# A streaming-encoder layer on 8 cores: the LN2 preparation of the next group placed inside the FFN1 loop, and both modulations done by ScalarE out of PSUM

## What was changed

`s1_tr`, run for all 64 blocks, no longer scales on VectorE (into a float32 tile) and shifts on GpSimd: eight ScalarE activations, one for each 128 columns, do both from PSUM, and are one scheduled operation. `ln2uT` is split into `ln2_a` (load, statistics, normalised xn2) and `ln2_b` (transposes and modulation, whose eight activations also become one scheduled operation). For the next group the four parts are called behind pieces 2, 6, 8 and 12 of the FFN1 loop, and no longer between FFN1 and FFN2. The load of a block is issued in its `ln2_a`.

```diff
                     S.op("pe", tr, reads=[Txn[b % 2], Tid], writes=[TpT])
                     u_ = uT[b % 2]
-                    S.op("dve", lambda e: e.tensor_tensor(utmp[:], pT[:], modc[:, 1, :].unsqueeze(2).to_broadcast([128, 8, 128]), ALU.mult),
-                         reads=[TpT, Tmodc], writes=[Tutmp])
-                    S.op("pool", lambda e: e.tensor_tensor(u_[:], utmp[:], modc[:, 0, :].unsqueeze(2).to_broadcast([128, 8, 128]), ALU.add),
-                         reads=[Tmodc, Tutmp], writes=[TuT[b % 2]])
+
+                    def ev(e):
+                        for k in range(8):
+                            i = e.activation(u_[:, k, :], pT[:, k, :], AF.Identity, bias=modc[:, 0, k:k + 1], scale=modc[:, 1, k:k + 1])
+                        return i
+                    S.op("act", ev, reads=[TpT, Tmodc], writes=[TuT[b % 2]])
...
+                def ln2_a(g, j):
+                    gp = g % 2
+                    blk = g * GRP + j
+                    src = x1g[gp][:, j, :]
+                    Tsrc = Tx1g[gp][j]
+                    S.dma("sp", src, x1d[blk], reads=[Tx1d[blk]], writes=[Tsrc])
...
+                    S.op("act", lambda e: e.activation(rsC[:, 0:1], mvC[:, 1:2], AF.Ln, bias=EPS), reads=[TmvC], writes=[TrsC])
+                    S.op("act", lambda e: e.activation(rsC[:, 0:1], rsC[:, 0:1], AF.Exp, scale=-0.5), reads=[TrsC], writes=[TrsC])
...
+                    S.op("act", lambda e: e.activation(xn2[:], src, AF.Identity, bias=rsC[:, 1:2], scale=rsC[:, 0:1]),
+                         reads=[Tsrc, TrsC], writes=[Txn2])
+
+                def ln2_b(g, j):
...
+                    S.op("pe", tr, reads=[Txn2, Tid], writes=[TpT])
+
+                    def ev(e):
+                        for k in range(8):
+                            i = e.activation(u2T[gp][:, k, j * 128:(j + 1) * 128], pT[:, k, :], AF.Identity,
+                                             bias=modc[:, 2, k:k + 1], scale=modc[:, 3, k:k + 1])
+                        return i
+                    S.op("act", ev, reads=[TpT, Tmodc], writes=[Tu2T[gp]])
+
                 def ln2uT(g):
...
                     for j in range(GRP):
...
+                        ln2_a(g, j)
+                        ln2_b(g, j)
...
                         S.op("pool", lambda e, rr=rr, jj=jj: e.tensor_tensor(hT2[:, jj, :], rr[:], rr[:], ALU.mult), reads=[Trr], writes=[ThT])
+                        if g + 1 < NG:
+                            if jj == 2:
+                                ln2_a(g + 1, 0)
+                            elif jj == 6:
+                                ln2_b(g + 1, 0)
+                            elif jj == 8:
+                                ln2_a(g + 1, 1)
+                            elif jj == 12:
+                                ln2_b(g + 1, 1)
                     ck(12)
-                    if g + 1 < NG:
-                        ln2uT(g + 1)
```

More of the change, by code:

```diff
@@ L828, in build_nc, with f @@
                 fb = [(pS, TpS), (pO, TpO), (pU, TpU), (pG, TpG)]
+                def ln2_a(g, j):
[4 more added lines that the diff above has]
+                    S.dma("sp", src, x1d[blk], reads=[Tx1d[blk]], writes=[Tsrc])
+                    def f(e):
+                        e.bn_stats(stC[:, 0, :], src[:, 0:512])
+                        return e.bn_stats(stC[:, 1, :], src[:, 512:1024])
+                    S.op("dve", f, reads=[Tsrc], writes=[TstC])
+                    S.op("dve", lambda e: e.bn_aggr(mvC[:], stC[:].rearrange("p a b -> p (a b)")), reads=[TstC], writes=[TmvC])
+                    S.op("act", lambda e: e.activation(rsC[:, 0:1], mvC[:, 1:2], AF.Ln, bias=EPS), reads=[TmvC], writes=[TrsC])
+                    S.op("act", lambda e: e.activation(rsC[:, 0:1], rsC[:, 0:1], AF.Exp, scale=-0.5), reads=[TrsC], writes=[TrsC])
+                    S.op("dve", lambda e: e.scalar_tensor_tensor(rsC[:, 1:2], mvC[:, 0:1], -1.0, rsC[:, 0:1], ALU.mult, ALU.mult),
+                         reads=[TmvC, TrsC], writes=[TrsC])
+                    S.op("act", lambda e: e.activation(xn2[:], src, AF.Identity, bias=rsC[:, 1:2], scale=rsC[:, 0:1]),
+                         reads=[Tsrc, TrsC], writes=[Txn2])
@@ new lines, in ln2_b, with tr @@
+                def ln2_b(g, j):
+                    gp = g % 2
+                    def tr(e):
+                        for k in range(8):
+                            i = e.transpose(pT[:, k, :], xn2[:, k * 128:(k + 1) * 128], identb[:])
+                        return i
+                    S.op("pe", tr, reads=[Txn2, Tid], writes=[TpT])
+                    def ev(e):
+                        for k in range(8):
+                            i = e.activation(u2T[gp][:, k, j * 128:(j + 1) * 128], pT[:, k, :], AF.Identity,
+                                             bias=modc[:, 2, k:k + 1], scale=modc[:, 3, k:k + 1])
+                        return i
+                    S.op("act", ev, reads=[TpT, Tmodc], writes=[Tu2T[gp]])
@@ L830, in ln2uT @@
                 def ln2uT(g):
-                    gp = g % 2
                     for j in range(GRP):
[L833 to L860, removed]
```

## The program it belongs to

```python
def reference(x, c, ...):                       # x (2, 8192, 1024) float32, one layer
    mod = silu(c) @ w_ada + b_ada
    shift1, scale1, gate1, shift2, scale2, gate2 = split(mod, 6)
    u = layer_norm(x) * (1 + scale1) + shift1
    m = token_mixer(u)          # u @ w_in, retention heads and GLA heads over the sequence, @ w_out
    x = layer_norm(ALPHA * x + gate1 * m, ln1_w, ln1_b)
    u2 = layer_norm(x) * (1 + scale2) + shift2
    f = square(relu(u2 @ w_ff1)) @ w_ff2        # 1024 -> 4096 -> 1024
    return layer_norm(ALPHA * x + gate2 * f, ln2_w, ln2_b)
```

## Where the time went without the edit

| what | value |
|---|---|
| time, median of 2 runs | 1961.86 us (1956.17 to 1967.55) |
| the profiled execution's own time | 1965.32 us |
| span of its slowest core | 1964.3 us |
| busy: PE / DVE / ACT / POOL | 75% / 47% / 34% / 42% |
| 250 to 770 us (pre blocks), busy of 520 us: PE / DVE / ACT / POOL | 459.05 / 442.34 / 240.38 / 216.53 us |
| 790 to 1290 us (main blocks), busy of 500 us: PE / DVE / ACT / POOL | 370.06 / 343.96 / 213.54 / 371.57 us |
| 1470 to 1964 us (FFN), busy of 494 us: PE / DVE / ACT / POOL | 400.06 / 82.61 / 150.15 / 181.22 us |
| FFN, PE idle before the LN2 transposes until xn was written (6 groups) | 60.3 us |

### Profiler output for the unedited kernel

The page is one execution under the profiler, slowest core; times in us unless marked ns, Lnnn a source line. Parts: engine busy times, 40 slices in busy tenths (PEclk is TensorE's granted clock), DMA queues, the critical chain, the costliest instruction groups (busy, mean ns, idle before and its releaser), DMA issues.

```text
span 1964.3 us, 27852 instructions; the slowest of 8 cores (1948.1 to 1964.3 us)
## 1 busy us (share of the span) xinstructions
PE 1469.8 (75%) x9240; PEld 859.6 (44%) x9240; DVE 928.0 (47%) x1811; ACT 666.0 (34%) x1225; POOL 833.0 (42%) x722
## 2 busy tenths in 40 slices
PE   0389688888888888777777777720687797797796
PEld 0133254444455445444444444410545554564563
DVE  0001288888888886767666676620011121121111
ACT  0000144444444445444444444412313323423421
POOL 0000134344444445768676777640322532442442
PEclk9977699999999999899898888855898998898898
DMA  9855211121211110011010100029910110110000
GB/s 174 194 172 210 65 52 61 56 64 52 64 54 63 56 61 29 25 36 36 24 48 25 48 25 35 12 50 196 169 46 13 44 43 1 44 43 12 33 23 22
DMA packets 46390, 121.59 MB, mean 62 GB/s; under 512 B 3469, under 2 KB 11678, under 8 KB 45226
## 3 DMA queue, kind: packets, MB, share of 16 engines
q1 hardware_dynamic: 38874, 93.54, 14.5%
q0 software_dynamic: 7376, 26.28, 8.2%
HBM read 129.31 MB, written 16.78 MB: 74 GB/s over the span
## 4 chain that ended last, share of the span: by engine, by line
PE 47%; DVE 20%; DMA 9%; POOL 9%; issue 9%; ACT 4%; another core or an unknown queue 1%; DVEq 0%; POOLq 0%; SPq 0%; ACTq 0%
PE pAB L396 15%; PE pAB L892 12%; POOL uT L387 5%; DMA wst<-w_ada 5%; PE pAB L244 3%; DVE S L538 3%; DVE utmp L385 3%; PE pU L875 2%; PE pG L875 2%; DVE R L518 2%; PE pS L875 2%; PE pO L875 2%; DMA x1g<-x1d 2%; DMA rowbc<-rows 1%
## 5 line engine op out<-in xcount | busy, mean ns | idle before, releaser
L396 PE MATMUL pAB<-w_in_bf,uT 128*128 128x512 bf16 x1920 | 481.4, 399 | 55.8 <-DVE x1o L727 24.1
L396 PEld LDWEIGHTS pAB<-w_in_bf,uT 128*128 128x128 bf16 x1920 | 184.8, 103 | 285.7 <-issue 118.6
L892 PE MATMUL pAB<-w_bf,hT 128*128 128x512 bf16 x1024 | 234.8, 394 | 9.2 <-DMA w_bf<-w_ff 7.0
L387 POOL TENSOR_TENSOR uT<-utmp,modc 128x1024 bf16<-128x1024 f32 x64 | 133.6, 2088 | 206.1 <-DVE utmp L385 198.3
L881 POOL TENSOR_TENSOR hT<-rl 128x512 bf16<-128x512 f32 x128 | 133.0, 1039 | 111.2 <-ACT rl L880 96.2
L244 PE MATMUL pAB<-wst,sB 128*128 128x512 f32 x192 | 109.2, 734 | 87.2 <-DMA wst<-b_ada 87.2
L914 POOL TENSOR_TENSOR ob<-ob,rowbc 128x1024 f32<-128x1024 f32 x16 | 37.6, 2350 | 320.0 <-ACT ob L912 320.0
L892 PEld LDWEIGHTS pAB<-w_bf,hT 128*128 128x128 bf16 x1024 | 103.2, 101 | 138.0 <-issue 26.1
L896 DVE TENSOR_TENSOR x2p<-pAB,gate_bc 128x512 f32<-128x512 f32 x32 | 22.1, 691 | 239.0 <-PE pAB L892 239.0
L344 DVE TENSOR_TENSOR t<-kf,rt 128x256 f32<-128x256 f32 x64 | 123.8, 1935 | 0.0
L244 PEld LDWEIGHTS pAB<-wst,sB 128*128 128x128 f32 x192 | 43.6, 233 | 151.5 <-issue 151.5
(11 more groups left out here) (181 smaller groups left out, 2970.2 us busy)
## 6 DMA issues: line engine op xcount, KB each, us to landing
wst<-w_ada SPq DMA_DIRECT2D x12, 2048.0 KB
xt<-xp SPq DMA_DIRECT2D x48, 512.0 KB, 3.8
w_bf<-w_ff POOLq DMA_DIRECT2D x2, 8192.0 KB, 87.9
xt<-xm SPq DMA_DIRECT2D x16, 512.0 KB, 4.0
x1d<-x1o SPq DMA_DIRECT2D x16, 512.0 KB, 2.9
x1g<-x1d SPq DMA_DIRECT2D x16, 512.0 KB, 4.9
out<-ob SPq DMA_DIRECT2D x16, 512.0 KB, 2.6
w_in_bf<-w_in POOLq DMA_DIRECT2D x1, 7200.0 KB, 57.7
```

The lines of the kernel that those rows point to most:

```text
L387: S.op("pool", lambda e: e.tensor_tensor(u_[:], utmp[:], modc[:, 0, :].unsqueeze(2).to_broadcast([128, 8, 128]), ALU.add), reads=[Tmodc, T ...
L396: i = e.matmul(bank[:, 0:ncols], lhsT=uT[b % 2][:, k, :], rhs=w_in_bf[:, k, c0:c0 + ncols], start=(k == 0), stop=(k == 7))
L892: ii = e.matmul(bank, lhsT=hT[:, k, j * 128:(j + 1) * 128], rhs=w2_bf[:, k, c * 512:(c + 1) * 512], start=(k == 0), stop=(k == 31))
```

## Expected

Three stages were added separately: early blocks limited by a nearly full TensorE, last blocks by VectorE's chain, FFN by TensorE's waits. 1962 + 5 - 18 - 10 = 1939 us; it predicted 1938 us, range 1906 to 1968 us.

## On the chip

New time over old: 0.9611, so faster.

The changed kernel takes 1886.04 us (median) against 1959.28 us before; the ratio is 0.9611, 95% interval 0.9588 to 0.9635. That is 3.9% faster, well outside the predicted range of 1906 to 1968 us. Some executions of either kernel ran several per cent slower at a lower granted clock; ratios compare the fast ones alone, and 1961.86 us in the table ahead was the median of the first two executions.

What follows compares the result with a forecast made beforehand.

Steps and rivals of the forecast that it cites:

- the early blocks: First 48 blocks, 10.7 us each, TensorE nearly full: +0.1 us per block, about +5 us in all, uncertain by 25.
- the FFN: Seven groups: TensorE's 8.6 us preparation wait vanishes but is largely given back; -1.5 us a group, -10 us.
- the main blocks: Last 16 blocks, carried by VectorE's chain: scaling and some GpSimd contention go, 1.1 us a block, -18 us.
- The freed time: Early blocks: TensorE's 0.97 us wait for xn before the transposes should go.
- ScalarE's price: Early blocks: eight activations, 3.2 us as one group, precede the glrT copy, making glrT 1.1 us late.
- the removed wait: FFN: 8.6 us of TensorE waiting per group vanishes, but some 5 us returns at the transposes of piece 6.
- The way to a slower kernel: Activations keep 4.33 us when grouped: early blocks lose 1.2 us each, FFN groups about 1 us; about 2010 us.

## Afterwards

### Why the prediction was wrong: the early blocks were mis-sized

It forecast 1938 us; 1886 us was measured.

**Main cause.** The gain comes from the blocks' modulation, not from the FFN: with the modulation alone changed, the kernel took 1886.34 us (0.961 of the time before). Two ways of nearly the same length had set the time of an early block. One is the way of uT: VectorE updates R and S and then scales (1.22 us), GpSimd shifts (2.15 us), TensorE projects, and its state matmuls release the next update of R. The other is VectorE's own order: scaling, rotary, layer-norm statistics, then xn, which releases the transposes. On this second way GpSimd's shift held a VectorE multiply of two SBUF operands that takes 0.42 us by itself, and stretched it to 2.12 us; another GpSimd operation stretched the last of the statistics from 0.16 to 0.60 us. The profile's chain before ran along the first way, and the second was 0.24 us a block shorter where they met. The change shortened both: uT goes through ScalarE, and VectorE's order lost 1.22 us of scaling and 1.70 and 0.44 us of such holding in every early block. These blocks became 51.9 us shorter in sum, the main blocks 25.5 us.

The experiments lengthened VectorE's order again and left uT with ScalarE. With a useless GpSimd operation of the old size put back, 48 us of the roughly 73 us were lost again, with the multiply at 2.12 us; with a useless VectorE multiply alone put back, 18 us; with both, all of it (1975.19 us, 1.0055 of the time before). So the load on VectorE and GpSimd is by itself enough to hold the old time, and the larger part is GpSimd's. That the way of uT had to become shorter as well is read from the chain and not shown by a run: no run relieved VectorE and left uT on its old way.

The Trainium skill, page "SBUF — State Buffer", section "Who interferes with whom", says that a VectorE instruction with two SBUF inputs contends with a GpSimd instruction that reads SBUF, that the port pair the two share is an exclusive lock, and that the order of issue decides who blocks. By that rule the trace agrees: the multiply started 0.31 us behind the GpSimd operation, and took 2.12 us beside it and 0.42 us without.

**The early blocks, forecast +5 us, measured -51.9.** This is the step that failed. The direction of each term was right, the sizes were not: the forecast had noticed GpSimd's 2.15 us operation beside the 2.12 us multiply, but gave its relief no size beyond TensorE's visible wait.
- The freed time was counted as 0.97 us, the wait in front of the transposes. It was more: from the first projection that reads the new uT to the next transposes the block went from 6.10 to 4.70 us, so 1.40 us. VectorE's order also delayed the small GpSimd operation on the statistics, which stands ahead of Kd in GpSimd's order, and so the matmuls for S. TensorE showed no row for that wait except a gap between two matmul groups.
- ScalarE's price was counted as 1.1 us, measured 0.35 us. The eight activations took 2.91 us, not 3.2; the logit matmul came 0.60 us later, not 1.1; and the projection behind it came only 0.35 us later, since before the change that projection needed two things that ended together, the logit matmul and uT from GpSimd (512.23 and 512.24 us). The forecast charged the delay of the logit in full.
- Net: -1.05 us a block (10.73 to 9.68), where +0.1 was forecast. 48 such blocks make -50 us.

**The main blocks, forecast -18 us, measured -25.5.** VectorE's chain was named rightly; its relief was 1.6 us a block instead of 1.1. With the GpSimd operation put back alone this stage lost 21.5 us, with the VectorE multiply alone 11.6, with both 31.1. How GpSimd's part divides between the held multiplies and GpSimd's own full queue was not separated.

**The FFN, forecast -10 us, measured about -2.5 in the traces and none in the times.** That the removed wait would be given back was right, and so was the reason: x1g arrives after FFN1 has come to the piece behind which the transposes stand. The wait itself was 10.0 us a group and not 8.6 (the forecast spread the sum of six groups, 60.3 us, over seven). The given-back part was under-counted: the statistics of the loaded block ended 18.1 us into FFN1, where the forecast had 16 and the trace of before 17.1, and after the wait of 5.68 us TensorE ran at the lower granted clock, which cost 2.3 us in the next two pieces (3.62 and 2.52 instead of 1.91 us each). With the load of x1g issued ahead of the output store on the same queue, and nothing else changed, the kernel took 1846.97 us (0.9427), and FFN2 started 35.3 us after FFN1: the reordering had a gain to give, and one late load hid it.

**The way to a slower kernel** (eight activations at 4.33 us) did not come: issued as one group they took 2.91 us.

### What to carry to other kernels

When an operation's row is several times longer than its size asks for, and has no idle time ahead of it, look at what the other engine does in those microseconds: the row may be a wait, and moving the other engine's work then frees both. Several ways through a block can be equally long; find all that end within a few tenths of a microsecond of each other before pricing the relief of one. A wait on a chain is not the whole price of the chain: follow it to every engine whose program order stands behind it, and credit a new delay only beyond what already ended at the same time. Work moved into a loop must have its input by then; look at what stands ahead of its load in the queue.

### What the runs showed of the hardware

- A VectorE multiply of two SBUF operands, 128x256, took 0.42 us alone and 2.12 us beside a GpSimd operation of 2.15 to 2.27 us; a VectorE operation on one column took 0.16 us alone and 0.60 us beside one of 0.73 us. The profile counts the held time as busy.
- Eight ScalarE activations of 128x128 from PSUM, 0.47 us each by their rows, took 2.91 us as a group without waits, and 4.33 us where each waited for the one before.
- TensorE matmuls took about twice their time (16 in 3.62 us instead of 1.91) at the granted clock of 0.50 after a wait of 5.68 us.
